# A two-layer trunk with experts: the first pair of expert jobs written ahead of the loop, the job list and the selections moved

## The diff under test

Every engine but SyncE runs pair 0 as straight code ahead of the wait for `jobs_ready` and the load of the register, and its loop starts at pair 1; SyncE sends pair 0's remaining pieces ahead of that wait. On VectorE `tokens_lo(0)` moves up into the middle of the job list's chain of small operations. `select_tokens` of the next pair moves from the head of a pair to behind piece 4 of the OPENING, `select_slots` from there to behind piece 7.

```diff
--- before.py
+++ after.py
@@ -554,9 +554,9 @@
                 sp.wait_ge(zd_ready, ZD[1, "w_o" if i < 2 else "end"])
                 moe_piece(piece_at(0) + i, i, OPENING[i], 0, (0, 1), False)
 
+            moe_blocks(0, (0, 1), N_RAW_P)
             sp.wait_ge(jobs_ready, 1)
             n_pairs = sp.value_load(job_i[0:1, N_JOBS:N_JOBS + 1], min_val=NE // 2, max_val=N_JOBS // 2)
-            moe_blocks(0, (0, 1), N_RAW_P)
             with sp.Fori(1, n_pairs) as pair:
                 e = [sp.value_load(job_i[0:1, ds(2 * pair + s, 1)], min_val=0, max_val=NE - 1) for s in range(2)]
                 moe_blocks(pair, e)
@@ -957,8 +957,6 @@
                                    ACT.Identity).then_inc(f_hi_ready, 1)
 
             tokens_hi(0)
-            act.wait_ge(jobs_ready, 1)
-            last_pair = act.value_load(job_i[0:1, N_JOBS + 3:N_JOBS + 4], min_val=NE // 2 - 1, max_val=N_JOBS // 2 - 1)
 
             def pair_of_jobs(pair, more):
 
@@ -975,7 +973,10 @@
                 if more:
                     tokens_hi(pair + 1)
 
-            with act.Fori(0, last_pair) as pair:
+            pair_of_jobs(0, True)
+            act.wait_ge(jobs_ready, 1)
+            last_pair = act.value_load(job_i[0:1, N_JOBS + 3:N_JOBS + 4], min_val=NE // 2 - 1, max_val=N_JOBS // 2 - 1)
+            with act.Fori(1, last_pair) as pair:
                 pair_of_jobs(pair, True)
             pair_of_jobs(last_pair, False)
             act.wait_ge(gain_ps, 1)
@@ -1463,11 +1464,15 @@
                         ffn_turned_lo(n - 1)
                     lo(ffn_at(n) + 1 + i, slots[i])
 
-            def moe_blocks(pair, first, fold=None):
+            def moe_blocks(pair, first, more):
 
                 n, p0 = N_FFB + pair * N_EB, piece_at(pair)
                 for i in range(first, len(OPENING)):
                     lo(p0 + i, i % N_RAW_P)
+                    if more and i == 4:
+                        select_tokens(pair + 1)
+                    if more and i == 7:
+                        select_slots(pair + 1)
                     if i == 5:
                         silu_t(n, 0, EB)
                         dve.wait_ge(piece_used, p0 + 4)
@@ -1478,8 +1483,8 @@
                     if i == 9:
                         dve.wait_ge(piece_used, p0 + 8)
                         act_of(n, 1, EB)
-                if fold is not None:
-                    fold()
+                if not more:
+                    fold_in()
                 with dve.Fori(1, N_EB) as b:
                     p1 = p0 + STEADY_AT + MOE_PIECES * (b - 1)
                     for i in range(MOE_PIECES):
@@ -1606,7 +1611,6 @@
                 dve.tensor_tensor(tok_lo[t].rearrange("p (h n) -> p h n", h=2), by_half[:, :, t, :],
                                   tok_hi[:, t, :].bitcast(f32).rearrange("p (h n) -> p h n", h=2), ALU.subtract).then_inc(tok_lo_ready, 1)
             select_slots(0)
-            tokens_lo(0)
             link(dve.tensor_tensor(cmp3[:, 0], low8, over[:, :].unsqueeze(1).broadcast_to([P, NE, NE]), ALU.mult))
             link(dve.tensor_reduce(prev[:, :], cmp3[:, 0], AX.X, ALU.add))
             link(dve.memset(job_f[:, :], 0.0))
@@ -1619,6 +1623,7 @@
             for q in range(3):
                 link(dve.tensor_scalar(oh[:, q, :], prev[:, :], float(q), None, ALU.is_equal))
             link(dve.tensor_tensor(oh, oh, over[:, :].unsqueeze(1).broadcast_to([P, 3, NE]), ALU.mult))
+            tokens_lo(0)
             link(dve.tensor_tensor(w4, oh.unsqueeze(2).broadcast_to([P, 3, 2 * NT, NE]),
                                    both.unsqueeze(1).broadcast_to([P, 3, 2 * NT, NE]), ALU.mult))
             link(dve.tensor_reduce(got, w4, AX.X, ALU.add))
@@ -1635,8 +1640,6 @@
                                    job_f[:, N_JOBS + 2:N_JOBS + 3], ALU.add))
             link(dve.tensor_scalar(job_f[:, N_JOBS + 3:N_JOBS + 4], job_f[:, N_JOBS:N_JOBS + 1], 1.0, None, ALU.subtract))
             dve.tensor_copy(job_i[0:1, :], job_f[0:1, :]).then_inc(jobs_ready, 1)
-            dve.wait_ge(jobs_ready, 1)
-            last_pair = dve.value_load(job_i[0:1, N_JOBS + 3:N_JOBS + 4], min_val=NE // 2 - 1, max_val=N_JOBS // 2 - 1)
 
             def add_in(k, src):
                 return dve.scalar_tensor_tensor(out=xT[:, k, :], in0=src, scalar=mods[:, 3, 16 + k:17 + k],
@@ -1654,15 +1657,11 @@
             def pair_of_jobs(pair, more):
 
 
-                if more:
-                    select_tokens(pair + 1)
                 dve.wait_ge(selt_ps, pair + 1)
                 by_slot = bank(3).rearrange("p (s n) -> p s n", s=2)
                 dve.tensor_reduce(slot_gate, by_slot, AX.X, ALU.add).then_inc(selt_ready, 1)
                 dve.tensor_scalar(sel_t[:, :, :], by_slot, 0.0, None, ALU.is_gt).then_inc(selt_ready, 1)
-                if more:
-                    select_slots(pair + 1)
-                moe_blocks(pair, N_SPLIT, None if more else fold_in)
+                moe_blocks(pair, N_SPLIT, more)
                 nxt = piece_at(pair + 1)
                 dve.wait_ge(selt_ready, 2 * (pair + 1))
                 for s in range(2):
@@ -1681,7 +1680,10 @@
                 dve.wait_ge(comb_done, pair + 2)
 
             lo(piece_at(0) + 2, 2)
-            with dve.Fori(0, last_pair) as pair:
+            pair_of_jobs(0, True)
+            dve.wait_ge(jobs_ready, 1)
+            last_pair = dve.value_load(job_i[0:1, N_JOBS + 3:N_JOBS + 4], min_val=NE // 2 - 1, max_val=N_JOBS // 2 - 1)
+            with dve.Fori(1, last_pair) as pair:
                 pair_of_jobs(pair, True)
             pair_of_jobs(last_pair, False)
             for k in range(KC):
@@ -2385,9 +2387,10 @@
                 if k % 4 == 3:
                     last.then_inc(gather_ps, 1)
             keep(4, 6)
+            pair_of_jobs(0, True)
             pe.wait_ge(jobs_ready, 1)
             last_pair = pe.value_load(job_i[0:1, N_JOBS + 3:N_JOBS + 4], min_val=NE // 2 - 1, max_val=N_JOBS // 2 - 1)
-            with pe.Fori(0, last_pair) as pair:
+            with pe.Fori(1, last_pair) as pair:
                 pair_of_jobs(pair, True)
             pair_of_jobs(last_pair, False)
```

## The program it belongs to

```python
D_MODEL, SEQ, DEPTH, N_EXPERTS, TOP_K, D_FF_EXPERT = 1024, 256, 2, 8, 2, 3584

def _swiglu(h, w1, w3, w2):
    return (jax.nn.silu(h @ w1) * (h @ w3)) @ w2

def _moe(h, router, w1, w3, w2):
    b_, s_, d_ = h.shape
    t = h.reshape(-1, d_)
    logits = (t @ router).astype(jnp.float32)
    vals, idx = lax.top_k(logits, TOP_K)
    wts = jax.nn.softmax(vals, axis=-1)
    gate = jnp.sum(jax.nn.one_hot(idx, N_EXPERTS, dtype=jnp.float32) * wts[..., None], axis=1).astype(h.dtype)
    y = jnp.zeros_like(t)
    for e in range(N_EXPERTS):
        y = y + gate[:, e:e + 1] * _swiglu(t, w1[e], w3[e], w2[e])
    return y.reshape(b_, s_, d_)

def reference(x, c, ...):
    for l in range(DEPTH):
        # adaLN, three mixers, gated sum, output projection, residual
        ...
        h, gate = _ada(x, c, ada_w[l, 1], ada_b[l, 1], norm_g[l, 1])
        y = _swiglu(h, ...) if l % 2 == 0 else _moe(h, ...)
        x = x + gate * y
    return _rms(x, final_norm_g)
```

## The kernel as it stood

| what | value |
|---|---|
| time, median of 3 runs | 1913.88 us (1907.04 to 1914.73) |
| profiled execution, its own time | 1909.53 us |
| its span | 1907.6 us, granted clock 0.983 |
| PE busy | 1841.7 us (97%) |
| PEld busy | 1519.1 us (80%) |
| DVE busy | 1450.9 us (76%) |
| ACT busy | 960.1 us (50%) |
| the chain that ended last | PE 87%, DVE 8%, ACT 2%, issue 2%, DMA 1% |
| `w_lo` on DVE (L1421) | 369 times, mean 2289 ns |
| `w_hi` on ACT (L854) | 369 times, mean 1919 ns |

### One profiled run, no edit

How to read it: one execution, slowest core, us unless ns; L and a number is a source line. 1 busy time by engine, 2 the same in 40 slices (tenths; PEclk the granted TensorE clock), 3 DMA queues, 4 the chain that set the end, 5 groups by cost and what they waited for, 6 DMA issues and landing times.

```text
span 1907.6 us, 29358 instructions
## 1 busy us (share of the span) xinstructions
PE 1841.7 (97%) x11563; PEld 1519.1 (80%) x11563; DVE 1450.9 (76%) x1380; ACT 960.1 (50%) x845; POOL 102.8 (5%) x148
## 2 busy tenths in 40 slices
PE   7999999999999989997999999999999999999998
PEld 4878888788878678886888888888888888878886
DVE  5767667655545676455999999999999999989997
ACT  2131211444421312113777777777777777667775
POOL 0402211000011011000000000000000000000000
PEclk9999999999999999998999999999999999999999
DMA  9824467755264333233999998999989999889993
GB/s 379 276 96 160 159 217 241 261 191 177 87 234 142 111 123 134 91 132 123 336 372 369 368 369 305 365 365 373 368 304 355 375 369 373 306 324 367 369 370 142
DMA packets 220746, 504.59 MB, mean 265 GB/s; under 512 B 9904, under 2 KB 36784, under 8 KB 220544
## 3 DMA queue, kind: packets, MB, share of 16 engines
q1 hardware_dynamic: 208480, 460.65, 66.5%
q0 software_dynamic: 12192, 42.86, 6.6%
HBM read 502.43 MB, written 1.05 MB: 264 GB/s over the span
## 4 chain that ended last, share of the span: by engine, by line
PE 87%; DVE 8%; ACT 2%; issue 2%; DMA 1%; SPq 0%; DVEq 0%; ACTq 0%
PE ps L1707 26%; PE ps L2133 19%; PE ps L2135 19%; PE ps L2134 19%; DVE wide L1039 2%; DVE conv_y L1206 2%; PE ps L2339 1%; PE ps L2149 1%; DMA scr<-in_ada_w 1%; DVE w_lo L1421 1%; DVE scr L1017 1%; ACT w_hi L854 1%; DMA wide<-in_ada_w 0%; PE ps L2165 0%; PE ps L1987 0%
## 5 line engine op out<-in xcount | busy, mean ns | idle before, releaser
L1421 DVE TENSOR_TENSOR w_lo<-ring,w_hi 128x2048 fp32r<-128x2048 f32 x369 | 839.8, 2289 | 150.0 <-ACT w_hi L854 148.0
L854 ACT ACTIVATE w_hi<-ring 128x2048 fp32r<-128x2048 f32 x369 | 707.4, 1919 | 314.6 <-PE ps L2135 314.4
L2133 PE MATMUL ps<-w_hi,f_hi 128*128 128x512 f32 x1072 | 424.8, 396 | 13.7 <-issue 6.8
L2135 PE MATMUL ps<-w_hi,f_lo 128*128 128x512 f32 x1072 | 419.5, 391 | 0.0
L2134 PE MATMUL ps<-w_lo,f_hi 128*128 128x512 f32 x1072 | 419.0, 391 | 0.0
L1707 PE MATMUL ps<-h,ring 128*128 128x256 f32 x1392 | 324.4, 391 | 1.0 <-ACT h L708 0.7
L1707 PEld LDWEIGHTS ps<-h,ring 128*128 128x128 f32 x1392 | 268.0, 195 | 48.1 <-issue 8.2
L2133 PEld LDWEIGHTS ps<-w_hi,f_hi 128*128 128x128 f32 x1072 | 202.1, 188 | 58.3 <-issue 15.0
L2135 PEld LDWEIGHTS ps<-w_hi,f_lo 128*128 128x128 f32 x1072 | 202.0, 188 | 43.7
L2134 PEld LDWEIGHTS ps<-w_lo,f_hi 128*128 128x128 f32 x1072 | 202.5, 189 | 41.2
L2133 PE MATMUL ps<-w_hi,act_hi 128*128 128x512 f32 x536 | 216.0, 403 | 2.4 <-DVE w_lo L1421 1.5
(11 more groups left out here) (304 smaller groups left out, 1476.0 us busy)
## 6 DMA issues: line engine op xcount, KB each, us to landing
ring<-in_moe_w SPq DMA_DIRECT2D x336, 1024.0 KB, 7.1
ring<-in_w_in SPq DMA_DIRECT2D x20, 2048.0 KB, 9.7
wide<-in_ada_w POOLq DMA_DIRECT2D x80, 512.0 KB, 4.9
ring<-in_ffn_w SPq DMA_DIRECT2D x66, 512.0 KB, 4.5
ring<-in_w_o SPq DMA_DIRECT2D x4, 2048.0 KB, 11.2
scr<-in_ada_w SPq DMA_DIRECT2D x4, 1024.0 KB, 10.7
ring<-in_rwkv_proj SPq DMA_DIRECT2D x2, 2048.0 KB, 9.7
scr<-in_ada_w SPq DMA_DIRECT2D x4, 512.0 KB, 14.5
```

The source lines that it names most:

```text
L854: act.activation(w_hi[:, slot % N_SPLIT, :], pieces[:, slot, :], ACT.Identity).then_inc(hi_ready, 1)
L1421: dve.tensor_tensor(w_lo[:, slot % N_SPLIT, :], pieces[:, slot, :], w_hi[:, slot % N_SPLIT, :].bitcast(f32), ALU.subtract).then_inc(split_ ...
L2133: pe.matmul(dst, lh, rh, start=first, stop=False, skip_group_check=True)
L2135: return pe.matmul(dst, ll, rh, start=False, stop=last, skip_group_check=True)
```

## Timing with the edit

Run time went down by 0.52%.

The changed kernel took 1901.26 us, the median of 5 runs (1899.29 to 1904.77). The kernel before took 1912.21 us, the median of its 5 runs (1907.04 to 1914.73). The ratio is 0.9948, with a 95% interval of 0.9928 to 0.9968, so between 6 and 14 us were won. The profiled execution has a span of 1900.6 us, 7.0 us less than before, at a granted clock of 0.984.

A forecast was written before the change was run, and what follows sets the result against it. From the start of the experts TensorE's matmul chain was taken to set the pace. Terms 6.4 + 2.4 - 0.7 - 1.0, about 7 us, came off a start of 1912: predicted 1905 us, range 1899 to 1911.

The forecast's parts named there:

- likeliest class: Whole kernel: time within 0.5% of before, chance 0.70, against 0.26 for faster and 0.04 for slower.
- losing case: All three openings: 2.0 us more between splits stalls TensorE and the clock drops; loses 1.3 us, about 1915 us.
- The hole at the start: Start of the experts: TensorE begins the first weight piece at about 894.4 us, not 900.86, taking 6.4 us out.
- The half clock: Pair 0's first piece: 12 matmuls at 0.23 us and not 0.43, another 2.4 us if the clock holds.
- A stall at piece 3: Pair 0's opening: VectorE finishes piece 3 by about 904.1 us, TensorE asks at 903.4; some 0.7 us lost.
- The register load coming back between pairs: Between pairs 0 and 1: the 1.4 us load comes back once, perhaps 1 us of it in view.
- The selections, counted as nothing: Head of each pair: selections of 0.88 and 1.11 us move between the splits; no TensorE hole of size there, nothing counted.

## Afterwards

### Why the prediction was right in its mechanism, and which terms were off

The main cause of the gain is that TensorE no longer waits for the job list before its first weight piece. With that wait alone put back into the changed kernel, on TensorE only, the time was 1909.98 us, against 1910.09 for 31 runs of the kernel before beside it (ratio 1.0004, interval 0.9993 to 1.0015): by the medians nothing of the gain was left. The changed kernel took 1901.26 us. Times below are read from one trace of each kernel, counted from the start of the fills, the unused matmuls on constants that TensorE runs just ahead of the experts; the opening is the first ten weight pieces of a pair.

**The time.** Forecast were 1905 us, with 1899 to 1911 as range. The measured 1901.26 lies inside. The likeliest class forecast was "within 0.5%" of before; the ratio came out at 0.9948, 0.52% faster, just over that line, with an interval (0.9928 to 0.9968) that reaches to both sides of it. The forecast gain was 7 us; the trace shows 9.3 from the fills to the end. The forecast started from 1912 us, which is 2 above the median of the 31 later runs of the kernel before (1910.09). The forecast's losing case was put at about 1915 us, though its own terms, a loss of 1.3 from 1912, give 1913.3.

**The hole at the start: right.** The forecast said that TensorE would begin the first piece 6.4 us earlier, held only by the split of the gathered tokens. The piece came 2.10 us after the start of the fills instead of 8.24, so 6.1 us earlier, released by that split. The forecast start was 1.8 us after the fills' start, 0.3 earlier than it came: the job list's small operations now stand ahead of the split, which began 1.57 us after ScalarE had started to round these tokens (895.77 - 894.20), and 1.06 before (892.93 - 891.87).

**The half clock: right, the size a little too large.** The forecast counted 2.4 us for all twelve matmuls of the first piece at 0.43 us. The trace of the kernel before has that pitch only up to the tenth (905.26), and 0.24 behind it. In the changed kernel the pitch was 0.23 us from the start. With the wait left in and only its hole filled (23 more filling matmuls on the kernel before), the opening after the first piece took 29.98 us instead of 31.99, so the clock alone is 2.0 us. The Trainium skill, in "TensorE: Matmul & The Clock Gate", Part 1, gives 426.7 ns from start to start for 512 columns at 1.2 GHz and 215.7 ns at 2.4 GHz. The trace agrees with the first (0.43 us at a granted clock of 0.50); at a granted clock of 1.00 these matmuls, each with its own weight load, come every 0.23 us.

**A stall at piece 3, 0.7 us: too large.** VectorE finished piece 3's split just behind TensorE's need, as forecast, but less far behind. TensorE stood idle for 0.22 us at piece 3, and from start to start its matmuls there lie 0.61 us apart and not 0.23, so 0.4 us went. Its opening took only 0.14 us more from the first piece than in the kernel with the hole filled (30.12 against 29.98), which loses a little elsewhere.

**The register load coming back between pairs, 1.0 us: wrong.** The forecast let the load of the loop's register show once, between pairs 0 and 1. This is the first step that failed. From the end of pair 0's opening to the slots' transposes of pair 1 the kernel before took 220.87 us and the changed one 220.88, though the load now lies in that stretch on TensorE, VectorE and ScalarE. In the kernel before the load stood in TensorE's hole, and from the list's writing to the first matmul it took 1.4 us. At its new place TensorE's last matmul of pair 0 and its first of pair 1 begin 0.24 us apart (1144.87 and 1145.11), as they did before (1150.54 and 1150.78). That TensorE still has matmuls at work there is the likely reason; no run shows it apart.

**The selections, counted as nothing: wrong.** VectorE makes them for the next pair, and they left the head of a pair for places between its splits of the weights. This is the second step. It was argued that TensorE has no hole of size at either place. That holds for the kernel before, but at the head of a pair piece 3's split waits behind them, and once TensorE starts earlier it runs out there. With the selections put back at the head of the pair, TensorE stood 2.04 us ahead of piece 3 in pair 0, whose opening took 1.63 us more, and pairs 1 and 2 took 0.98 and 0.36 us more. The kernel took 1903.79 us against 1901.26; the trace shows a difference, and the medians, within the noise of each other, don't show it alone.

**Pairs 1 and 2: a gain that the forecast didn't have.** Against the kernel before their openings took 0.56 and 0.58 us less. Not all of it is the selections' place. Half of it lies in the second half of the opening (12.30 us and not 12.58), which the selections at the head leave at 12.30. What the kernel before also has in these pairs is two table loads of 1.28 us each on ScalarE, which are gone from the changed kernel. No run puts the table loads back alone, so their share stays open.

**The terms as measured:** 6.1 for the start, 2.0 for the clock, -0.1 for the stall, 0 for the register, 1.1 in pairs 1 and 2 and 0.2 in the last pair, where the clock's moment differs from run to run: 9.3 us. That the forecast 7.1 comes as near as that is partly luck: the start and the clock were taken 0.7 us too large together, the others 2.9 us too small. The terms are from one profile of each kernel; the medians, with 6 to 14 us, are in line with the sum. One run is not: by its trace the kernel with TensorE's wait put back should still have been 3.1 us faster than the kernel before, and its median showed none of that.

**What was ruled out.** SyncE's weight stream also starts earlier in the changed kernel, at 215 GB/s before 895 us where there was next to none before. With its wait for the list put back alone the kernel took 1901.55 us (ratio 0.9955 to the kernel before, interval 0.9940 to 0.9970), and pair 0's opening ended 32.23 us after the fills' start instead of 32.22. The ring already held six pieces, and the seventh was rounded by ScalarE only at 909.36 us in the changed kernel.

### What to carry to other kernels

Where the first rounds of a loop are certain, write them ahead of the wait for the number of rounds: the wait is then hidden by the work, and here the register load behind it, 1.4 us in the open, cost nothing between two dense stretches of matmuls. Price such a hole as its length plus what follows it at the lower clock. When an engine off the chain has small jobs to place, ask which of its results is wanted soonest, and put them behind that one: a sum of idle time over the stage doesn't show it. And look at what else the rewriting of a loop has changed, as the table loads here.

### What the runs showed of the hardware that was not expected

- A hole of 1.78 us on TensorE left the granted clock at 1.00 (first piece at 0.23 us a matmul); so did one of 2.04 us in the kernel with the selections at the head. Holes of 5.20 and 6.77 us were followed by matmuls every 0.43 us. The Trainium skill says in "TensorE: Matmul & The Clock Gate", Part 1, that the clock is low after idling; the two long holes agree.
- In the last pair all six kernels have a hole of 3.15 to 3.17 us, with half clock behind it. The Trainium skill says in "TensorE: Matmul & The Clock Gate", Part 1, that the number of slow matmuls differs between runs of one kernel. The traces agree: two kernels with the same code there ran about 8 and 14 matmuls every 0.43 us (granted clock 0.66 and 0.50 in 1680 to 1685 us), and were 1.3 us apart some 18 us later.
- With pair 0 in the loop ScalarE makes two table loads of 1.28 us in each of pairs 1 and 2 (the kernel before, and the one with more fills). The four kernels with pair 0 as straight code have none there.
- Code that is the same in all six kernels brought TensorE to the fills at 891.04 to 894.62 and 895.45 us. This spread of 4.4 us is half of the gain. Differences were therefore read from a mark just ahead of the changed part.
